# Expert rows beyond the first 128 in units of 32, in plain float32 with four column tiles

## What was changed

The first 128 rows of an expert go as a block as before. What lies beyond goes in units of 32 rows, and each expert has at least one unit. A unit uses the raw weights in plain float32, one matmul where the block has three; the 32 rows are the stationary operand, and four matmuls write the four groups of 32 partitions of a bank, each with a quarter of the output columns. The first half of the block's down projection is done inside the unit loop, anew in each turn of it. The raw w1 and w3 get two buffers, raw w2 keeps one; the split weights have one buffer for each part instead of four turning slots. Loads are issued when the units of an expert are done, and the rows that are not written are filled in pieces of 32.

```diff
-MAXBLK = NE + (SEQ + NS) * 2 // P
+TAIL = 32
+TILES = P // TAIL
+MAXT = NE + (SEQ + NS) * 2 // TAIL
...
-                        reload(1)
-                        reload(2)
                         total = count_all(sp_)
-                        with sp_.Fori(total + 1, MAXBLK + 2) as i:
-                            sp_.dma_start(y_dram[bass.ds(i * P, P), :], hn_dram[0:P, :]).then_inc(spare_filled, 16)
+                        with sp_.Fori(total, MAXT + 1) as i:
+                            sp_.dma_start(y_dram[bass.ds(i * TAIL + NE * P, TAIL), :], hn_dram[0:TAIL, :]).then_inc(spare_filled, 16)
...
+                        def expert(e, j):
+                            sp_.wait_ge(tails_done, e + 1)
+                            load(e + 1, 1 - j, 2)
+                            for m in range(2):
+                                load(e + 2, j, m)
...
+                        def first_down(k):
+                            wh, wl = w_down(w_hi), w_down(w_lo)
+                            pe.matmul(Y[0][:, :], hidT_hi[:, k, :], wh[:, k, 0:512], start=(k == 0), stop=False)
+                            pe.matmul(Y[0][:, :], hidT_hi[:, k, :], wl[:, k, 0:512], start=False, stop=False)
+                            pe.matmul(Y[0][:, :], hidT_lo[:, k, :], wh[:, k, 0:512], start=False, stop=(k == KF - 1))
...
+                        def tail(i, e, j):
+                            pe.wait_ge(t_x_in, i + 1)
+                            w13 = raw13[j][:, :].rearrange("p (m k n) -> p m k n", m=2, k=KD)
+                            for k in range(KD):
+                                for q in range(TILES):
+                                    ins = pe.matmul(UP_T[q * TAIL:(q + 1) * TAIL, :].rearrange("p (m n) -> p m n", m=2), xT_t[:, k, :],
+                                                    w13[:, :, k, q * P:(q + 1) * P], start=(k == 0), stop=(k == KD - 1))
+                            ins.then_inc(t_up_mm, 1)
...
+                            first_down(0)
+                            pe.wait_ge(t_rows, 16 * i + 32)
+                            first_down(1)
+                            tail_transposes()
+                            pe.wait_ge(t_hid, i + 1)
+                            pe.transpose(HID_T, hid_t[:, :], ident[:, :]).then_inc(t_hid_tp, 1)
+                            first_down(2)
+                            first_down(3)
+                            pe.wait_ge(t_hidT_in, i + 1)
+                            pe.wait_ge(t_y_in, i + 1)
...
+                            for k in range(KF):
+                                for q in range(TILES):
+                                    ins = pe.matmul(DOWN_T[q * TAIL:(q + 1) * TAIL, :], hidT_t[:, k * TAIL:(k + 1) * TAIL],
+                                                    w2[:, k, q * width:(q + 1) * width], start=(k == 0), stop=(k == KF - 1))
+                            ins.then_inc(t_down_mm, 1)
...
+                        def expert(e, two, j):                      # GpSimd
+                            first, end = span(pool, e)
+                            if not last(e):
+                                gather(e + 1)
+                            with pool.Fori(first, end) as i:
...
+                                    gather_tail(i + 1, at + (rest >> (12 * more)))
+                            if not last(e):
+                                split_w1(e + 1, *follow(two, j))
...
+                        def expert(e, two, j):                      # ScalarE
+                            split(e, two, j, 2)
+                            act.wait_ge(h1_mm, e + 1)
+                            act.activation(tanh_h[:, :], H1[:, :], ACT.Tanh, scale=0.5).then_inc(tanh_done, 1)
+                            split(e + 1, *follow(two, j), 0)
...
+                            with act.Fori(first, end) as i:
+                                tail(i, e)
+                            split(e + 1, *follow(two, j), 1)
...
+                        def expert(e, two, j):                      # VectorE
+                            split(e, two, j, 2)
+                            dve.wait_ge(tanh_done, e + 1)
+                            STT(up[:, :], tanh_h[:, :], 1.0, H1[:, :], ALU.add, ALU.mult).then_inc(up_done, 1)
+                            split(e + 1, *follow(two, j), 0, (0, 1) if last(e) else (0,))
...
+                                STT(hid[:, cols], up[:, cols], 0.5, H3[:, cols], ALU.mult, ALU.mult).then_inc(hid_ready, 1)
```

More of the change, by code:

```diff
@@ L142, in program @@
         with ExitStack() as body:
-            w_hi += [body.enter_context(nc.sbuf_tensor(f"w_hi{s}", [P, PART], F32R)) for s in range(2, SLOTS)]
-            w_lo += [body.enter_context(nc.sbuf_tensor(f"w_lo{s}", [P, PART], F32R)) for s in range(2, SLOTS)]
+            w_hi.append(body.enter_context(nc.sbuf_tensor("w_hi2", [P, PART], F32R)))
+            w_lo.append(body.enter_context(nc.sbuf_tensor("w_lo2", [P, PART], F32R)))
             with ExitStack() as mix_scope:
@@ L174, in program @@
                 vb_mm = sem("vb_mm")
-                p_hi = sem("p_hi")
-                p_lo = sem("p_lo")
-                x_kept = sem("x_kept")
+                p_hi = own_sem("p_hi")
+                p_lo = own_sem("p_lo")
+                x_kept = own_sem("x_kept")
                 ha_kept = sem("ha_kept")
                 s_out = sem("s_out")
[L180 to L185, removed]
+                s_kept = own_sem("s_kept")
+                prep_loaded = own_sem("prep_loaded")
+                prep_tp = own_sem("prep_tp")
+                prep_in = own_sem("prep_in")
+                pool_steps = own_sem("pool_steps")
+                p_raw = [own_sem(f"p_raw{i}") for i in range(RING)]
                 x_rows = a["x_prompt"].rearrange("b s d -> (b s) d")
@@ L1991, in w_up, with each_expert @@
[L1991 to L1998, removed]
+                    return eng.value_load(blk[0:1, 1, NE - 1:NE], min_val=1, max_val=MAXT)
+                def each_expert(eng, expert):
+                    for j in range(2):
+                        expert(j, 0, j)
+                    with eng.Fori(1, NE // 2 - 1) as two:
+                        for j in range(2):
+                            expert(two * 2 + j, two, j)
+                    for j in range(2):
+                        expert(NE - 2 + j, NE // 2 - 1, j)
@@ new lines, in follow, with last, raw_of @@
+                def follow(two, j):
+                    return two + j, 1 - j
+                def last(e):
+                    return isinstance(e, int) and e == NE - 1
+                def raw_of(e, j, m):
+                    if m == 2:
+                        return raw2
+                    if isinstance(e, int) and (e, m) == (0, 0):
+                        return shared[:, 0:PART]
+                    return raw13[j][:, m * PART:(m + 1) * PART]
+                raw_odd = [[sem(f"raw_odd{m}_{c}") for c in range(2)] for m in range(2)]
@@ new lines, in raw_in, with w_up, w_down @@
+                def raw_in(e, two, j, m, c):
+                    if m == 2:
+                        return raw_loaded[2][c], 16 * e + 16
+                    if j:
+                        return raw_odd[m][c], 16 * two + 16
+                    again = m == 0 and not (isinstance(e, int) and e == 0)
+                    return raw_loaded[m][c], 16 * two + (32 if again else 16)
+                def w_up(bank, m):
+                    return bank[m][:, :].rearrange("p (k n) -> p k n", k=KD)
+                def w_down(bank):
+                    return bank[2][:, :].rearrange("p (k n) -> p k n", k=KF)
@@ L2019, in reload @@
[L2019 to L2024, removed]
-                        sp_.wait_ge(rows_loaded, 16)
-                        for m in (1, 2):
-                            for c in range(2):
-                                load(0, m, c)
-                        reload(1)
-                        reload(2)
+                            into = raw2 if m == 2 else raw13[j][:, m * PART:(m + 1) * PART]
@@ new lines, in load @@
+                            loaded = raw_odd[m] if j and m < 2 else raw_loaded[m]
+                            for c in range(2):
+                                sp_.dma_start(into[:, c * RH:(c + 1) * RH].rearrange("p (k n) -> p k n", k=kc),
+                                              a[("w1", "w3", "w2")[m]][0, bass.ds(e, 1), c * kc * P:(c + 1) * kc * P, :].rearrange(
+                                                  "a (k p) n -> p (a k) n", p=P)).then_inc(loaded[c], 16)
+                        sp_.wait_ge(rows_loaded, 16)
@@ L2035, in _ @@
                         with sp_.Fori(0, total) as i:
                             sp_.sem_inc(spare_filled, 16)
-                        with sp_.Fori(3, NE) as e:
-                            reload(e)
+                        def expert(e, j):
[3 more added lines that the diff above has]
+                                load(e + 2, j, m)
+                        with sp_.Fori(0, NE // 2 - 1) as two:
```

(142 more changed lines are left out.)

231 lines of the change are left out of this document (112 added, 119 removed).

## The computation

```python
def grouped_ffn(xf, expert_idx, weights, w1_l, w3_l, w2_l):
    ...
    def expert_block(args):
        xb, e = args
        return (jax.nn.silu(xb @ w1_l[e]) * (xb @ w3_l[e])) @ w2_l[e]   # D = 1024, FF = 512
    y = lax.map(expert_block, (x_blocks, block_expert)).reshape(n_rows, D)
    return jax.ops.segment_sum(y * row_w[:, None], row_tok, num_segments=T + 1)[:T]
```

## Baseline

| | us |
|---|---|
| median of three runs | 2258.0 |
| lowest and highest | 2254.68 and 2258.91 |
| the profiled execution's own time | 2255.27 |
| its span in the profile | 2253.7 |
| TensorE matmuls busy, whole span | 2149.3 (95%) |
| VectorE busy | 1430.6 (63%) |
| ScalarE busy | 971.0 (43%) |
| GpSimd busy | 581.7 (26%) |
| TensorE busy from 1500 to 1700 us | 199.85 of 200 |
| moved by DMA from 1500 to 1700 us | 288 GB/s, the DMA engines 80% busy |
| mean granted TensorE clock | 0.977 |

### Profiler output for the unedited kernel

How to read it: one execution, slowest core, us unless ns; L and a number is a source line. 1 busy time by engine, 2 the same in 40 slices (tenths; PEclk the granted TensorE clock), 3 DMA queues, 4 the chain that set the end, 5 groups by cost and what they waited for, 6 DMA issues and landing times. The chain is left out here.

```text
span 2253.7 us, 34056 instructions
## 1 busy us (share of the span) xinstructions
PE 2149.3 (95%) x10539; PEld 1773.2 (79%) x10540; DVE 1430.6 (63%) x2866; ACT 971.0 (43%) x1569; POOL 581.7 (26%) x595
## 2 busy tenths in 40 slices
PE   6999999999899999994889999999999999899998
PEld 5878888888788888884778888888888878767775
DVE  5788888888566665564536465665566566846554
ACT  4433344444432222222435465665556465623332
POOL 1121111111244333332121223233332132233332
PEclk9999999999999999996999999999999999999999
DMA  6111110132534333324787677898787778943441
GB/s 231 60 38 66 65 60 37 65 112 92 187 107 136 121 121 117 103 91 147 292 309 256 219 266 289 292 363 289 283 294 260 289 290 305 334 169 125 158 141 49
DMA packets 160333, 407.13 MB, mean 181 GB/s; under 512 B 18835, under 2 KB 22347, under 8 KB 160014
## 3 DMA queue, kind: packets, MB, share of 16 engines
q1 hardware_dynamic: 138518, 337.17, 42.0%
q0 software_dynamic: 14560, 43.11, 5.8%
q10 hardware_dynamic: 7200, 26.22, 2.9%
HBM read 330.12 MB, written 84.82 MB: 184 GB/s over the span
## 5 line engine op out<-in xcount | busy, mean ns | idle before, releaser
L234 PE MATMUL bank<-w_hi,mix_x 128*128 128x512 f32 x816 | 333.3, 408 | 9.9 <-DMA mix_x<-xT_dram 4.0
L236 PE MATMUL bank<-w_hi,mix_x 128*128 128x512 f32 x816 | 323.8, 397 | 0.0
L235 PE MATMUL bank<-w_lo,mix_x 128*128 128x512 f32 x816 | 322.9, 396 | 0.0
L2113 PE MATMUL bank<-w_hi,x_hi 128*128 128x512 f32 x784 | 307.6, 392 | 8.1 <-POOL w_lo L2070 4.6
L2212 DVE TENSOR_TENSOR w_lo<-raw,w_hi 128x2048 fp32r<-128x2048 f32 x130 | 292.6, 2311 | 34.8 <-ACT w_hi L2149 34.7
L2115 PE MATMUL bank<-w_hi,x_lo 128*128 128x512 f32 x784 | 307.1, 392 | 0.0
L2114 PE MATMUL bank<-w_lo,x_hi 128*128 128x512 f32 x784 | 307.1, 392 | 0.0
L2149 ACT ACTIVATE w_hi<-raw 128x2048 fp32r<-128x2048 f32 x130 | 238.8, 1925 | 4.8 <-DMA raw<-in_w 4.8
L2070 POOL TENSOR_TENSOR w_lo<-shared,w_hi 128x2048 fp32r<-128x2048 f32 x31 | 157.2, 5071 | 231.7 <-DMA shared<-hn_dram,entry 131.9
L234 PEld LDWEIGHTS bank<-w_hi,mix_x 128*128 128x128 f32 x816 | 156.7, 192 | 42.0 <-issue 5.1
L236 PEld LDWEIGHTS bank<-w_hi,mix_x 128*128 128x128 f32 x816 | 156.3, 192 | 34.7
(11 more groups left out here) (316 smaller groups left out, 4222.1 us busy)
## 6 DMA issues: line engine op xcount, KB each, us to landing
raw<-in_w SPq DMA_DIRECT2D x128, 1024.0 KB, 8.5
shared<-in_w SPq DMA_DIRECT2D x64, 1024.0 KB, 8.6
y_dram<-y_sb ACTq DMA_DIRECT2D x50, 512.0 KB, 6.9
xT_dram<-mix_x SPq DMA_DIRECT2D x34, 512.0 KB, 3.5
mix_x<-xT_dram SPq DMA_DIRECT2D x34, 512.0 KB, 4.5
shared<-in_w_in SPq DMA_DIRECT2D x24, 512.0 KB, 6.5
small<-in_x_prompt SPq DMA_DIRECT2D x16, 512.0 KB
xr_sb<-in_x_prompt SPq DMA_DIRECT2D x16, 512.0 KB
```

Source lines behind the costliest of these rows:

```text
L234: pe.matmul(bank[:, :], x_hi[:, k, :], wh[:, k, :], start=(k == 0), stop=False)
L235: pe.matmul(bank[:, :], x_hi[:, k, :], wl[:, k, :], start=False, stop=False)
L236: ins = pe.matmul(bank[:, :], x_lo[:, k, :], wh[:, k, :], start=False, stop=(k == KD - 1))
L2113: pe.matmul(bank[:, :], x_hi[:, k, :], wh[:, k, :], start=(k == 0), stop=False)
```

## A guess before measuring

TensorE was taken to set the pace, with GpSimd's 26 us per expert as a floor. 2258 - 310 + 378 + 35 + 64 + 40 = 2465 us, lowered to a likeliest 2400 us, range 2240 to 2540.

## Timing with the edit

Slower: a run takes 13.4% more time than it did.

| | before | changed |
|---|---|---|
| median, us | 2256.34 (4 runs) | 2558.64 (4 runs) |
| lowest to highest, us | 2254.57 to 2258.91 | 2556.84 to 2563.13 |
| profiled execution's own time, us | 2255.27 | 2563.13 |
| its span, us | 2253.7 | 2561.5 |
| last block store issued, us into the span | 1966.8 | 2276.3 |

The ratio is 1.1342, with a 95% interval of 1.1321 to 1.1362: 302 us slower. The last block store moved by 309.5 us and what follows it kept its length, 287 us before and 285 us after, so the whole loss lies in the expert stage.

The account below looks back on a forecast made before the run.

Parts of the forecast that it names:

- The second blocks go: Expert stage: 49 blocks for 32 experts means 17 second blocks at 18.2 us each disappear, saving 310 us.
- An estimated 42 units at 9 us: Expert stage: 42 units of 32 rows add 378 us; ten further units repeating half the down projection add 35 us.
- 2 us for transposes and waits: Inside each unit: 2 us for nine transposes and waits, on top of 7 us of matmuls.
- About 2 us of waiting per expert: TensorE waits while ScalarE's and VectorE's weight splits stand ahead of the tanh and gated product: 64 us in all.
- The fills: At the start, SyncE issues some 120 spare fills instead of 16, delaying the second expert's w2: 40 us charged.
- GpSimd's 26 us per expert as a floor: GpSimd's two gathers of 10.6 us and split of 5 us: 26 us per expert, a floor nearly eating the saving.
- The estimates lean to the dear side, so 2400: The summed 2465 us was lowered to a likeliest 2400 us because the estimates were thought too dear.
- The strongest other side: Expert stage: about 36 units at 7 us, four tiles fully parallel, waits hidden: 2220 us; chance of faster 0.20.

Follow-up runs that it names:

- the kernel with the three edits: Changed kernel with the gated product ahead of the next w1 split, fills in pieces of 128 rows, and GpSimd not waiting for gathers to land: 2367.96 us, ratio 1.0475.

## Looking back

### Why the prediction was wrong

The direction was right and the size was not: 2400 us with a range of 2240 to 2540 us was forecast, 2558.64 us measured. **The main cause of the slowdown is waiting, not the new arithmetic.** TensorE's waits in the expert stage grew from 36 us to 291 us, while the kernel lost 302 us. Of the 291 us, 246.3 us are for the gated product alone: 104.7 us once, in the second expert, because SyncE issues 121 small fills before the next weight load, and 142 us in thirty experts, because a split that the product does not need stands ahead of it in the program. TensorE's busy time in the stage grew from 888 to 939 us. Three edits that change only in what order or in how many pieces things are issued took 191 us back (2558.64 to 2367.96 us); with them the same 6992 matmul records of the stage took 894 us at a mean granted clock of 0.96 instead of 939 us at 0.88, so most of that growth was the lower clock behind the waits.

- *The second blocks go, 17 x 18.2 = 310 us.* This held: 32 blocks are stored instead of 49.
- *An estimated 42 units at 9 us, 378 us, and 35 us for what the units beyond the first repeat.* There are 40 units. Their up and down matmuls took 4.6 and 1.9 us, 6.5 us where 7 was assumed, and 3.8 and 2.0 us once the clock stayed up. With 0.7 us for the small transposes a unit costs TensorE about 6.5 us in the kernel with the three edits, 40 x 6.5 = 260 us; the eight units beyond the first of their expert repeat twelve matmuls of 0.23 us, 22 us more. So an estimated 282 us of work stands against 310 us saved, and the 894 us of busy time against 888 us before say the same: the arithmetic about breaks even. The "2 us for transposes and waits" in the unit was too dear: the waits inside a unit were mostly hidden by the down projection that runs there.
- *About 2 us of waiting per expert, 64 us.* This step failed: it was 4.7 us in each of thirty experts, 142 us, plus a granted clock near 0.55 for some 4 us after it. The prediction saw the queue of splits ahead of the product, and mis-sized it. With the split of the next w1 moved behind the product the wait was 1.45 us, so that split alone made up 3.3 us of it. In one expert in the middle of the stage these are 2.29 us of VectorE's work and 0.94 us in which VectorE waits for ScalarE, whose weights are requested only when the units before are done and land 13.3 us later. The half clock behind each wait was not in the sum.
- *The fills, 120 issues at perhaps 0.7 us, charged with 40 us.* This step failed by its own row: 16 fills had taken 15.1 us before, 0.97 us from one to the next, and nothing in the trace said that a smaller piece would be issued faster. 121 took 120 us, and the next load behind them cost one wait of 104.7 us, where 40 us were charged. With nearly the same bytes in 31 pieces the wait was 12.7 us and the kernel 70 us faster.
- *GpSimd's 26 us per expert as a floor.* The size was right, 26.6 us from the start of a split to the landed rows in the changed kernel (1697.50 us to the gather at 1717.55 us and its median 6.6 us to landing), but it hardly bound there, as an expert took 31 us: taking its waits for landed rows away gained 9 us alone. It did bind, at 30.0 us, once the product came first; then the same edit gained 73 us.
- *"The estimates lean to the dear side, so 2400".* The sum was 2465 us; the correction had no row behind it and went the wrong way. Without it, and with the fills at the pace of their row (121 x 0.99 = 120 us instead of 120 x 0.7 = 84 us, 36 us more), the sum is 2501 us. That this comes within 58 us of the measured time is partly luck: the units and their repeats were charged 413 us where 282 us is the estimate from the traces, and that hides how much too small the waits were.
- *The strongest other side, about 36 units, four tiles fully parallel and the waits hidden, 2220 us.* The tiles did run in parallel: the 64 records of a unit's up projection, an estimated 13.7 us in turn, took 3.8 us with the three edits. The units were 40, and the waits were not hidden. The Trainium skill, "TensorE: Matmul & The Clock Gate", section "Measured speedup vs the span model", has 2.38x for three column tiles of 32; here four tiles of plain float32 gave 13.7 / 3.8 = 3.6x.

What stays open: with all three edits the kernel is still 110 us above the one before. Its waits in the stage sum to 138 us, 102 us more than before, 24 us of them a single one in the second expert while the fills move; that these are what remains was read from the trace, and no run removed them. Whether anything would be gained without them is open too: 894 us of busy time against 888 us before says about the same time, 282 us against 310 us of estimated work a gain of some 30 us if the clock never fell.

### What to carry to other kernels

When a change shortens the work of the busiest engine, walk through the programs of all the others at the new, shorter period, and put the operation that the busy engine waits for ahead of any prefetch, above all ahead of one that can itself wait for a transfer. Count the issues of a loop as well as its bytes: a finer unit multiplies the pieces of every bookkeeping copy, and a weight load that stands behind them in the same program comes late by all of them. An edit that gains little alone (9 us here) can gain much once the first limit is gone (73 us), so try it again after each step.

### What the runs showed of the hardware

A copy from device memory to device memory took SyncE a median of 517 ns to issue whether it moved 128 KB or 512 KB, and a turn of its loop 0.99 us with pieces of 128 KB and 0.97 us (the kernel before) or 1.05 us with pieces of 512 KB. A window of the changed kernel in which almost only its pieces of 128 KB move, and one of the kernel with pieces of 512 KB, in which weights and rows move too (us, length, busy us of the five engines, granted clock, DMA share, GB/s), show 135 GB/s with the DMA engines half idle, and 351 GB/s with them full:

```profile
1121.00:1197.00 76.00, 0.00 (x0) 0.00 (x0) 0.00 (x0) 0.00 (x0) 0.00 (x0) 0.52 0.47 135
```

```profile
1079.00:1125.00 46.00, 31.60 (x190) 22.18 (x189) 10.87 (x12) 11.30 (x14) 8.56 (x5) 0.73 1.01 351
```

The loads of the small stationary operands did not disturb the side by side work of the four column tiles. In the kernel with all three edits the groups of four records follow each other at 3.6 us / 16 = 0.22 us, hardly above the estimated 0.21 us of one record, though each of the 64 records has its own weight load of 128 rows by 32 columns, and all of them use the same rows. And a wait of 4.6 us cost more than itself: the granted clock behind it was 0.54 to 0.58, while behind a wait of 1.52 us of the kernel with all three edits it stayed at 1.00, as the window over a unit's up matmuls shows:

```profile
1540.30:1543.90 3.60, 3.60 (x66) 1.99 (x65) 2.01 (x4) 3.53 (x5) 0.00 (x0) 1.00 1.04 345
```
